# Hymba step, experts' stage: w3 of the next expert split a step ahead, raw weights released by halves, own buffer for raw w2

## The chip, the cores and the metric

One core of a Trainium2 chip runs the whole program. The metric is the device time of one execution in microseconds (us); before the change three runs gave 2269.64, 2272.65 and 2274.97 us (median 2272.65).

## What is computed

One inference step of a one-layer decoder: a mixer (mLSTM heads and chunk-MLP heads) over 2048 prompt rows and 8 sample rows, a hierarchical mixture of experts, and an embedding gate with a final norm. The change touches the experts alone. Each row is routed to 2 of 32 experts; the rows of an expert are gathered and go through a SwiGLU of its own three matrices, 1024x512, 1024x512 and 512x1024 in f32:

```python
def grouped_ffn(xf, expert_idx, weights, w1_l, w3_l, w2_l):
    ...
    counts = jnp.zeros((N_EXPERTS,), jnp.int32).at[e_flat].add(1)
    ...
    def expert_block(args):
        xb, e = args
        return (jax.nn.silu(xb @ w1_l[e]) * (xb @ w3_l[e])) @ w2_l[e]
```

## The kernel before, in words

The program is a row of blocks with a barrier between them. The first ones compute the mixer and the routing (to about 1068 us of the span), the last one the embedding gate (from about 1996 us). Between them stands the experts' block, lines 1997 to 2479, which this is about.

**Steps.** It runs 32 steps, one for each expert, in an order found at run time. A step takes the first 128 rows of its expert. An expert with more rows has a tail, cut into units of 32 rows. The units of expert s+1 are done in step s, which is then called tailed, because they use the raw matrices of s+1 as they were loaded; `each_step` runs two steps without a tail, pairs of a tailed step and one without, then tailed steps, and a last one without. Here 17 experts have tails with 25 units in all (once three, six times two, ten times one), so steps 2 to 25 are twelve pairs, 26 to 30 are tailed and 31 is the last.

**A matrix** is 2 MB and is loaded in two halves of 1 MB by SP (`load`, L2099) into `raw13` (w1 and w3) or into `shared` (w2, which there shares space with the very first w1). ACT rounds each half to `w_hi` (`split`, L2338), and DVE, or POOL for the second half of w1 (`split_w1`, L2174), takes the rest as `w_lo`. Matrix products are then three matmuls: hi*hi, lo*hi, hi*lo. The index m is 0 for w1, 1 for w3, 2 for w2.

**Work of a step on TensorE (PE)**, in this order: H1 (24 matmuls of 128x512 with w1, L2284 to L2286), H3 (24 with w3), the transposes of the next expert's rows and of `hid`, then `down(0)` and `down(1)` (12 matmuls each with w2, L2236 to L2238). In a tailed step each unit has 64 small matmuls with raw w1 and w3 (L2255), a `down(0)` of the step (repeated for each unit), the transposes of `hid_t` and of the next unit's rows, and 32 small matmuls with raw w2 (L2273). A unit needs of DVE two short operations, `up_t` and `hid_t` (L2431, L2433).

**DVE's order** in step s (L2450): `x_halves(s)` (the low part of the gathered rows), w3 and w2 of s, `up` and `hid`, `hidT_lo`, the first half of w1 of s+1, and then the units' `up_t` and `hid_t`. **ACT's order**: w3 of s, the copies of y, w2 of s, tanh, w1 of s+1, `hidT_hi`, `x_halves(s+1)`, the units. **SP's order**: when both low halves of w3 are done, load w3 of s+1; when those of w2 are done, w2 of s+1; at the first matmul of `down(1)` (`tails_done`), w1 of s+2. So in a tailed step the units wait for w3 of s+1, whose loads were issued in the same step.

**The plan of the steps** is worked out by DVE at the end of the block before (L1767 to L1835, `rank_steps` counts its operations). SP and POOL wait for its 30th operation before they load the first expert's w1 (`load_first`) and its list of rows; POOL then gathers the rows.

Of the kernel before, what the change touches and what calls it, by code (L numbers as in the profile page):

```python
# [20 lines left out]
P = 128  # L21
# [44 lines left out]
class Steps:  # L66
# [8 lines left out]
    def do(self, ins):  # L75
        ins.then_inc(self.sem, 1)
        self.n += 1
# [8 lines left out]
def program(nc, a, o):  # L86
    with ExitStack() as whole:
# [31 lines left out]
        ends_of = keep("ends_of", [P, 4], I32)  # L119
# [29 lines left out]
        with ExitStack() as body:  # L149
# [3 lines left out]
            with ExitStack() as mix_scope:  # L153
# [944 lines left out]
                with ExitStack() as two_scope:  # L1098
# [113 lines left out]
                    with nc.Block() as block:  # L1212
                        @block.sync
                        def _(sp_):
# [112 lines left out]
                            sp_.wait_ge(rank_steps, 30)  # L1327
                            expert = sp_.value_load(blk[0:1, 2, 0:1], min_val=0, max_val=NE - 1)
# [111 lines left out]
                        def _(act):  # L1440
# [109 lines left out]
                            routing_exps(NT, NS)  # L1550
                        @block.vector
                        def _(dve):
# [221 lines left out]
                            tl(4)  # L1774
                            dve.tensor_tensor_scan(others, ones[:, 0:NE], tailed, 0.0, ALU.mult, ALU.add).then_inc(rank_steps, 1)
                            tl(5)
                            TT(among, others, tailed, ALU.subtract).then_inc(rank_steps, 1)
                            TS(at_step[:, 0:1], others[:, NE - 1:NE], 2.0, -1.0, ALU.max, ALU.add).then_inc(rank_steps, 1)
                            TS(at_step[:, 1:2], others[:, NE - 1:NE], -1.0, float(NE), ALU.mult, ALU.add).then_inc(rank_steps, 1)
                            tl(8)  # L1780
                            TT(others, number[:, 0:NE], among, ALU.subtract).then_inc(rank_steps, 1)
                            TS(at_step[:, 1:2], at_step[:, 1:2], 4.0, -3.0, ALU.max, ALU.add).then_inc(rank_steps, 1)
                            tl(10)
                            TT(at_step[:, 2:3], at_step[:, 1:2], at_step[:, 0:1], ALU.min).then_inc(rank_steps, 1)
                            tl(11)
# [3 lines left out]
                            tl(14)  # L1789
# [3 lines left out]
                            TS(at_step[:, 6:7], at_step[:, 6:7], 3.0, None, ALU.add).then_inc(rank_steps, 1)  # L1793
                            tl(18)
# [3 lines left out]
                            tl(21)  # L1798
                            TT(at, at, apart, ALU.subtract).then_inc(rank_steps, 1)
                            tl(22)  # L1800
                            TT(at, at, tailed, ALU.mult).then_inc(rank_steps, 1)
                            tl(23)
                            TT(at, at, apart, ALU.add).then_inc(rank_steps, 1)
                            tl(24)
                            TT(placed[0], at.unsqueeze(1).to_broadcast([P, TABLE, NE]), number[:, :].unsqueeze(2).to_broadcast([P, TABLE, NE]), ALU.is_equal).then_inc(rank_steps, 1)
                            tl(25)
                            TT(placed[1], placed[0], number[:, 0:NE].unsqueeze(1).to_broadcast([P, TABLE, NE]), ALU.mult).then_inc(rank_steps, 1)
                            tl(26)
                            dve.tensor_reduce(step_of[:, 0, :], placed[1], AX, ALU.add).then_inc(rank_steps, 1)
                            tl(27)  # L1810
# [186 lines left out]
            with ExitStack() as expert_scope:  # L1997
# [100 lines left out]
                with nc.Block() as block:  # L2098
                    @block.sync  # L2099
                    def _(sp_):  # L2100
# [16 lines left out]
                        def step(s, more):  # L2117
# [654 lines left out]
```

## Time and profile before

| | us |
|---|---|
| median of three runs | 2272.65 |
| the profiled execution | 2279.43 |
| its span, first to last instruction | 2277.8 |
| PE busy | 2070.6 (91%) |
| DVE busy | 1449.4 (64%) |
| ACT busy | 954.0 (42%) |
| POOL busy | 616.6 (27%) |
| experts' block, from the first H1 to the last step's | 1080.7 to 1963.0 |

The page of the profile has the busy time of each engine, and the groups of instructions with their mean duration and with the idle time of the engine before them. The trace behind it answers three further views: who waited for whom (the waits), the instructions in order of time (the timeline), and busy time, granted clock and DMA share of given stretches (the windows). A matmul of 128x512 shows as 0.39 us, but they start every 0.227 us, since they are pipelined.

### The profile page before, as it was taken

What the parts mean: (1) busy time and instruction counts of PE and PEld (TensorE: products, weight loads), DVE (VectorE), ACT (ScalarE), POOL (GpSimd) and SP (SyncE); (2) the same over time, 40 slices, a digit from 0 to 9 for tenths busy, and PEclk for the clock granted to TensorE, in tenths of its full rate; (3) what the DMA queues carried; (4) which work ended last, traced back from release to release, by engine and by line L of the source; (5) the groups of instructions that cost most, each with busy time, mean ns of one, the idle gap of its engine ahead of it and who ended that gap; (6) DMA issues with size and microseconds to landing.
All of it is one profiled execution on the core that took longest, in us unless ns stands there. A gap on an engine that the chain in (4) does not pass through costs nothing. (4 is left out here: it accounts for less than half of the span.)

```text
span 2277.8 us, 36186 instructions
## 1 busy us (share of the span) xinstructions
PE 2070.6 (91%) x11832; PEld 1641.3 (72%) x11833; DVE 1449.4 (64%) x2831; ACT 954.0 (42%) x1547; POOL 616.6 (27%) x612
## 2 busy tenths in 40 slices
PE   6999999999899999992888888998888899789998
PEld 5878888888788888881666666666666666567775
DVE  5788788888566665556666655555566644745554
ACT  4434344444422222321655555555555554523332
POOL 1121110111333333331334323333334313033332
PEclk9999999999999999995899999999999999999999
DMA  7113322242643333322888877777788856644431
GB/s 228 60 64 118 117 91 95 108 163 96 203 102 115 120 120 129 116 71 99 314 290 302 296 255 244 247 261 246 248 300 297 289 202 225 223 163 142 157 136 51
DMA packets 160047, 404.62 MB, mean 178 GB/s; under 512 B 18999, under 2 KB 25711, under 8 KB 159602
## 3 DMA queue, kind: packets, MB, share of 16 engines
q1 hardware_dynamic: 138582, 346.87, 43.3%
q0 software_dynamic: 13504, 37.08, 5.4%
q10 hardware_dynamic: 7908, 20.06, 2.2%
q8 instruction: 23, 0.38, 0.1%
q14 instruction: 30, 0.25, 0.0%
HBM read 333.78 MB, written 88.36 MB: 185 GB/s over the span
## 5 line engine op out<-in xcount | busy, mean ns | idle before, releaser
L2426 DVE TENSOR_TENSOR w_lo<-raw,w_hi 128x2048 fp32r<-128x2048 f32 x99 | 276.1, 2817 | 123.5 <-ACT w_hi L2327 123.4
L249 PE MATMUL bank<-w_hi,mix_x 128*128 128x512 f32 x816 | 334.1, 409 | 10.2 <-DVE w_lo L232 4.3
L251 PE MATMUL bank<-w_hi,mix_x 128*128 128x512 f32 x816 | 324.2, 397 | 0.0
L250 PE MATMUL bank<-w_lo,mix_x 128*128 128x512 f32 x816 | 322.9, 396 | 0.0
L2327 ACT ACTIVATE w_hi<-raw 128x2048 fp32r<-128x2048 f32 x130 | 243.6, 1917 | 49.2 <-issue 26.7
L2284 PE MATMUL bank<-w_hi,x_pair 128*128 128x512 f32 x512 | 202.4, 395 | 13.3 <-DVE x_pair L2418 8.7
L2179 POOL TENSOR_TENSOR w_lo<-raw,w_hi 128x2048 fp32r<-128x2048 f32 x31 | 141.3, 4557 | 259.9 <-ACT w_hi L2327 259.8
L2285 PE MATMUL bank<-w_lo,x_pair 128*128 128x512 f32 x512 | 200.3, 391 | 0.0
L2286 PE MATMUL bank<-w_hi,x_pair 128*128 128x512 f32 x512 | 200.2, 391 | 0.0
L249 PEld LDWEIGHTS bank<-w_hi,mix_x 128*128 128x128 f32 x816 | 156.9, 192 | 42.5 <-issue 4.8
L251 PEld LDWEIGHTS bank<-w_hi,mix_x 128*128 128x128 f32 x816 | 156.3, 192 | 34.8
L250 PEld LDWEIGHTS bank<-w_lo,mix_x 128*128 128x128 f32 x816 | 157.4, 193 | 30.2
L2255 PE MATMUL bank<-raw,xT_t 128*32 128x256 f32 x1600 | 116.6, 456 | 54.2 <-DMA raw<-in_w 54.2
L2426 DVE TENSOR_TENSOR w_lo<-shared,w_hi 128x2048 fp32r<-128x2048 f32 x66 | 148.3, 2288 | 26.0 <-ACT w_hi L2327 24.4
L2236 PE MATMUL bank<-w_hi,hidT_hi 128*128 128x512 f32 x288 | 122.1, 424 | 36.1 <-DVE hidT_lo L2470 19.0
L263 POOL TENSOR_SCALAR stat<-stat 128x4 f32<-128x4 f32 (+3 forms) x67 | 13.5, 202 | 517.7 <-ACT junk L728 273.2
L2255 PEld LDWEIGHTS bank<-raw,xT_t 128*32 128x32 f32 x1600 | 60.8, 130 | 104.3 <-issue 83.1
L2327 ACT ACTIVATE w_hi<-shared 128x2048 fp32r<-128x2048 f32 x66 | 122.7, 1911 | 9.5 <-DMA shared<-in_w 9.5
L2284 PEld LDWEIGHTS bank<-w_hi,x_pair 128*128 128x128 f32 x512 | 96.7, 189 | 39.9 <-DVE w_lo L2426 11.0
L2641 PE MATMUL bank<-w_hi,hT_hi 128*128 128x512 f32 x272 | 113.8, 418 | 2.0 <-DVE hT_lo L2714 2.0
L2238 PE MATMUL bank<-w_hi,hidT_lo 128*128 128x512 f32 x288 | 114.8, 399 | 0.0
L2237 PE MATMUL bank<-w_lo,hidT_hi 128*128 128x512 f32 x288 | 114.6, 398 | 0.0
(367 smaller groups left out, 4252.5 us busy)
## 6 DMA issues: line engine op xcount, KB each, us to landing
raw<-in_w SPq DMA_DIRECT2D x126, 1024.0 KB, 8.9
shared<-in_w SPq DMA_DIRECT2D x66, 1024.0 KB, 10.2
y_dram<-in_x_prompt SPq DMA_DIRECT2D x12, 1472.0 KB, 7.0
xT_dram<-mix_x SPq DMA_DIRECT2D x34, 512.0 KB, 3.5
mix_x<-xT_dram SPq DMA_DIRECT2D x34, 512.0 KB, 4.5
y_dram<-y_sb ACTq DMA_DIRECT2D x32, 512.0 KB, 5.5
shared<-in_w_in SPq DMA_DIRECT2D x24, 512.0 KB, 6.8
small<-in_x_prompt SPq DMA_DIRECT2D x16, 512.0 KB
```

What stands on the lines that cost most here:

```text
L249: pe.matmul(bank[:, :], x_hi[:, k, :], wh[:, k, :], start=(k == 0), stop=False)
L250: pe.matmul(bank[:, :], x_hi[:, k, :], wl[:, k, :], start=False, stop=False)
L251: ins = pe.matmul(bank[:, :], x_lo[:, k, :], wh[:, k, :], start=False, stop=(k == KD - 1))
L2179: pool.tensor_tensor(w_lo[0][:, cols], raw_of(s, 0)[:, cols], w_hi[0][:, cols].bitcast(F32), ALU.subtract).then_inc(w1_lo, 1)
L2236: begun = pe.matmul(Y[n][:, :], hidT_hi[:, k, :], wh[:, k, cols], start=(k == 0), stop=False)
L2238: return begun, pe.matmul(Y[n][:, :], hidT_lo[:, k, :], wh[:, k, cols], start=False, stop=(k == KF - 1))
L2255: ins = pe.matmul(UP_T[q * TAIL:(q + 1) * TAIL, :].rearrange("p (m n) -> p m n", m=2), xT_t[:, k, :], w13[:, :, k, q * P:(q + 1) * P], sta ...
L2284: pe.matmul(bank[:, :], x_hi[:, k, :], wh[:, k, :], start=(k == 0), stop=False)
L2285: pe.matmul(bank[:, :], x_hi[:, k, :], wl[:, k, :], start=False, stop=False)
L2286: ins = pe.matmul(bank[:, :], x_lo[:, k, :], wh[:, k, :], start=False, stop=(k == KD - 1))
L2327: return act.activation(out, in_, ACT.Copy)
L2426: dve.tensor_tensor(w_lo[m][:, cols], raw_of(s, m)[:, cols], w_hi[m][:, cols].bitcast(F32), ALU.subtract).then_inc(signal, 1)
```

## The change

In the experts' block: (1) ACT copies both halves of w3 of s+1, and DVE does `x_halves(s+1)` and the first half of that w3, ahead of the units' loop of step s; DVE does its second half behind the loop. (2) SP loads each half as soon as its own low half is done. w3 and w1 of expert s+2 are both loaded in step s or early in s+1, a step sooner for w3. (3) Raw w2 has a buffer `raw2` of its own. (4) PE waits for w1 and w3 by halves inside H1 and H3, for `hidT_lo` by parts (`down_first`), and ahead of `down(1)` it waits for w1 of s+1 only in a tailed step. At the end of a tailed step it waits for the last `y_t`. (5) The first expert is found by three short operations at the front of the plan and read after 8 of them; SP loads its w1 once POOL's read of its list has landed; ACT rounds the first half of that w1 in the block before. (6) The plan has three large operations ahead of the barrier where it had seven; three more are done in step 0 by DVE (`rows_of_steps`).

```diff
@@ SP and POOL, end of the block before
-                            sp_.wait_ge(rank_steps, 30)
-                            expert = sp_.value_load(blk[0:1, 2, 0:1], min_val=0, max_val=NE - 1)
+                            sp_.wait_ge(rank_steps, 8)
+                            expert = sp_.value_load(ends_of[0:1, 4:5], min_val=0, max_val=NE - 1)
+                            sp_.wait_ge(entry_loaded, 16)
@@ ACT, end of the block before
+                            act.wait_ge(raw_loaded[0][0], 16)
+                            copy(w_hi[0][:, 0:RH], shared[:, 0:RH]).then_inc(hi_ready, 1)
@@ DVE, the plan
+                            STT(apart, tailed, 64.0, number[:, 0:NE], ALU.mult, ALU.add).then_inc(rank_steps, 1)
+                            tl(5)
+                            dve.tensor_reduce(at_step[:, 7:8], apart, AX, ALU.min).then_inc(rank_steps, 1)
+                            tl(6)
+                            TS(ends_of[:, 4:5], at_step[:, 7:8], -1.0, None, ALU.add).then_inc(rank_steps, 1)
...
@@ experts' block
-                raw2 = shared[:, 0:PART]
+                raw2 = eb("raw2", [P, PART])
@@ SP
-                        def step(s, more):
-                            x1 = expert_at(sp_, s + 1)
-                            wait_lo(sp_, s, 1, 1)
-                            load(x1, 1, raw_loaded[1])
-                            wait_lo(sp_, s, 2, 1)
-                            load(x1, 2, raw_loaded[2])
-                            x2 = expert_at(sp_, s + 2) if more else None
-                            sp_.wait_ge(tails_done, s + 1)
-                            if more:
-                                load(x2, 0, raw_next)
-                            else:
-                                load_gate(0)
+                        def step(s, tailed, last=False):
+                            x1 = expert_at(sp_, s + 1)
+                            for c in range(2):
+                                wait_lo(sp_, s, 2, c)
+                                load(x1, 2, c)
+                            x2 = None if last else expert_at(sp_, s + 2)
+                            if tailed:
+                                sp_.wait_ge(tails_done, s + 1)
+                            for m in range(2):
+                                for c in range(2):
+                                    if m or not tailed:
+                                        wait_lo(sp_, s + 1, m, c)
+                                    if last:
+                                        load_gate(m, c)
+                                    else:
+                                        load(x2, m, c)
@@ PE
-                            pe.wait_ge(hidT_lo_ready, 2 * s + 2)
+                        def down_first(s):
+                            ready_down(s)
+                            for k in range(KF):
+                                if k < 2:
+                                    pe.wait_ge(hidT_lo_ready, 2 * s + 1 + k)
+                                down(0, k)
...
-                                for c in range(2):
-                                    wait_lo(pe, s, m, c)
...
+                                    if k % (KD // 2) == 0:
+                                        wait_lo(pe, s, m, k // (KD // 2))
...
-                            if not last:
+                            if tailed:
                                 for c in range(2):
                                     wait_lo(pe, s + 1, 0, c)
...
+                            if tailed:
+                                pe.wait_ge(t_y_in, end + 1)
@@ ACT
                         def step(s, tailed, last=False):
-                            split(s, 1)
...
                                 x_halves(s + 1)
+                            split(s + 1, 1)
                             if tailed:
                                 with act.Fori(first, end) as i:
                                     tail(i, s)
@@ DVE
                         def step(s, tailed, last=False):
-                            x_halves(s)
                             if tailed:
                                 first, end = span(dve, s + 1)
-                            split(s, 1)
+                            if first_step(s):
+                                rows_of_steps()
                             split(s, 2)
...
-                            else:
-                                split(s + 1, 0, (0,))
+                                split(s + 1, 1, signal=gate_lo)
+                                return
+                            split(s + 1, 0, (0,))
+                            x_halves(s + 1)
+                            split(s + 1, 1, (0,))
                             if tailed:
                                 with dve.Fori(first, end) as i:
                                     tail(i)
+                            split(s + 1, 1, (1,))
```

The order of DVE's instructions in a tailed step that is followed by one without a tail, from `hidT_lo` on. `w_lo0`, `w_lo1`, `w_lo2` are the low parts of w1, w3, w2; `bank0` and `bank1` hold the transposed rows; L2477 in the first and L2513 in the second are the units' loop. Before:

```order
L2470 TENSOR_TENSOR hidT_lo<-bank7,hidT_hi 128x384 [waits hidT_hi_ready]
L2426 TENSOR_TENSOR w_lo0<-raw13,w_hi0 128x2048 [waits hi_ready]
L2477 UNCONDITIONAL_BRANCH
L2431 SCALAR_TENSOR_TENSOR up<-tanh_h,bank2 128x128 [waits t_tanh]
L2433 SCALAR_TENSOR_TENSOR up<-up,bank2 128x128 [waits t_up]
L2477 COMPARE_AND_BRANCH
L2418 TENSOR_TENSOR x_pair<-bank0,x_pair 128x512 [waits xe_hi_ready]
L2418 TENSOR_TENSOR x_pair<-bank1,x_pair 128x512 [waits xe_hi_ready]
L2426 TENSOR_TENSOR w_lo1<-raw13,w_hi1 128x2048 [waits hi_ready]
```

With the change:

```order
L2503 TENSOR_TENSOR hidT_lo<-bank7,hidT_hi 128x384 [waits hidT_hi_ready]
L2443 TENSOR_TENSOR w_lo0<-raw13,w_hi0 128x2048 [waits hi_ready]
L2435 TENSOR_TENSOR x_pair<-bank0,x_pair 128x512 [waits xe_hi_ready]
L2435 TENSOR_TENSOR x_pair<-bank1,x_pair 128x512 [waits xe_hi_ready]
L2443 TENSOR_TENSOR w_lo1<-raw13,w_hi1 128x2048 [waits hi_ready]
L2513 UNCONDITIONAL_BRANCH
L2448 SCALAR_TENSOR_TENSOR up<-tanh_h,bank2 128x128 [waits t_tanh]
L2450 SCALAR_TENSOR_TENSOR up<-up,bank2 128x128 [waits t_up]
L2513 COMPARE_AND_BRANCH
L2443 TENSOR_TENSOR w_lo1<-raw13,w_hi1 128x2048 [waits hi_ready]
```

Three operations, both halves of `x_pair` and one of w3, now stand ahead of the units' two.

SP's loads in the loop of the tailed steps at the end. Before:

```order
L2106 DMA raw13<-in_w3 128x4x512
L2106 DMA raw13<-in_w3 128x4x512
L2106 DMA shared<-in_w2 128x2x1024 [waits c_silu]
L2106 DMA shared<-in_w2 128x2x1024
L2106 DMA raw13<-in_w1 128x4x512
L2106 DMA raw13<-in_w1 128x4x512
```

With the change:

```order
L2110 DMA raw2<-in_w2 128x2x1024
L2110 DMA raw2<-in_w2 128x2x1024
L2110 DMA raw13<-in_w1 128x4x512
L2110 DMA raw13<-in_w1 128x4x512
L2110 DMA raw13<-in_w3 128x4x512 [waits c_silu]
L2110 DMA raw13<-in_w3 128x4x512 [waits c_silu]
```

w3, which came first in a step and was for the next expert, now comes last and is for the one after it.

## Rows read from the trace of the kernel before

**Rows 1.** The page: the span.
```profile
span 2277.8 us, 36186 instructions
```
**Rows 2.** Waits of PE (PEld: its weight loads), 1115 to 1990 us: total, times, longest.
```profile
PE bank L2255 <- DMA raw<-in_w: 54.2, 17, 4.7
PE bank L2236 <- DVE hidT_lo L2470: 17.7, 14, 1.3
PE bank L2236 <- DVE w_lo L2426: 17.1, 13, 1.4
...
PEld bank L2284 <- DVE w_lo L2426: 11.0, 17, 1.1
```
**Rows 3.** Windows: us, busy PE, PEld, DVE, ACT, POOL, PEclk, DMA share, GB/s.
```profile
1112.00:1963.00 851.00, 758.79 (x5243) 559.62 (x5242) 499.76 (x409) 457.93 (x488) 276.12 (x139) 0.97 0.75 266
...
1234.40:1257.50 23.10, 19.67 (x131) 14.70 (x133) 16.14 (x11) 10.84 (x11) 11.34 (x6) 0.93 0.95 330
```
**Rows 4.** The page's groups: count, busy, mean ns of one, idle before.
```profile
L2327 ACT ACTIVATE w_hi<-raw 128x2048 fp32r<-128x2048 f32 x130 | 243.6, 1917 | 49.2 <-issue 26.7
...
L2255 PE MATMUL bank<-raw,xT_t 128*32 128x256 f32 x1600 | 116.6, 456 | 54.2 <-DMA raw<-in_w 54.2
```
**Rows 5.** Timeline of PE: start, us; in brackets idle before and its releaser.
```profile
1201.18 5.35 PE L2255 MATMUL bank<-raw,xT_t 128*32 128x256 f32 x64 [3.40 <-DMA raw<-in_w]
...
1229.41 0.47 PE L2236 MATMUL bank<-w_hi,hidT_hi 128*128 128x512 f32 x1 [1.26 <-DVE hidT_lo L2470]
...
1434.17 3.64 PE L2255 MATMUL bank<-raw,xT_t 128*32 128x256 f32 x64
...
1884.60 5.22 PE L2255 MATMUL bank<-raw,xT_t 128*32 128x256 f32 x64 [2.15 <-DMA raw<-in_w]
...
1913.23 3.66 PE L2255 MATMUL bank<-raw,xT_t 128*32 128x256 f32 x64 [1.63 <-DMA raw<-in_w]
```
**Rows 6.** Timeline of DVE and POOL in step 5, one without a tail.
```profile
1216.31 4.49 DVE L2426 TENSOR_TENSOR w_lo<-raw,w_hi 128x2048 fp32r<-128x2048 f32 x2 [7.54 <-ACT w_hi L2327]
...
1225.30 0.68 DVE L2461 SCALAR_TENSOR_TENSOR up<-tanh_h,bank 128x512 f32<-128x512 f32 x1
1226.70 0.75 DVE L2466 SCALAR_TENSOR_TENSOR hid<-up,bank 128x128 f32<-128x128 f32 x2 [0.73 <-PE bank L2286]
1226.92 4.57 POOL L2179 TENSOR_TENSOR w_lo<-raw,w_hi 128x2048 fp32r<-128x2048 f32 x1 [18.09 <-ACT w_hi L2327]
...
1228.70 0.56 DVE L2470 TENSOR_TENSOR hidT_lo<-bank,hidT_hi 128x384 fp32r<-128x384 f32 x1 [0.69 <-ACT hidT_hi L2327]
1229.17 4.47 DVE L2426 TENSOR_TENSOR w_lo<-raw,w_hi 128x2048 fp32r<-128x2048 f32 x1
...
1231.64 2.87 POOL L2161 DMA_INDIRECT shared<-hn_dram,entry  x1
1233.57 1.27 DVE L2418 TENSOR_TENSOR x_pair<-bank,x_pair 128x512 fp32r<-128x512 f32 x2
```
**Rows 7.** L2106, 1234 to 1241 us, four loads of 1 MB: issue to landing.
```profile
DMA to landing us min/median/max: 7.6/10.7/12.4
```
**Rows 8.** Timeline of the entry: plan, gather, first loads, first H1, H1 of step 1.
```profile
1053.24 0.14 DVE L1813 TENSOR_SCALAR ends_of<-at_step 128x1 int32<-128x1 f32 x1
...
1061.62 1.05 POOL L1984 DMA_INDIRECT shared<-hn_dram,entry  x1 [5.96 <-DMA entry<-list_dram]
...
1071.32 2.81 SPq L2106 DMA_DIRECT2D raw<-in_w  x4
...
1080.71 0.80 PE L2284 MATMUL bank<-w_hi,x_pair 128*128 128x512 f32 x1 [8.70 <-DVE x_pair L2418]
...
1112.07 0.39 PE L2284 MATMUL bank<-w_hi,x_pair 128*128 128x512 f32 x1
```
**Rows 9.** Timeline of the end: `up` of step 31, first of the next block.
```profile
1977.87 0.69 DVE L2461 SCALAR_TENSOR_TENSOR up<-tanh_h,bank 128x512 f32<-128x512 f32 x1
...
1996.42 0.19 POOL L2576 COPY yi<-yrow 128x2 int32<-128x2 int32 x1 [45.99 <-POOLq L2098]
```

More of the change, by code:

```diff
@@ L118, in program @@
         blk = keep("blk", [P, 3, TABLE], I32)
-        ends_of = keep("ends_of", [P, 4], I32)
+        ends_of = keep("ends_of", [P, 5], I32)
         yrow = keep("yrow", [P, 2, NTILE], I32)
@@ new lines, in _ @@
+                            tl(29)
+                            TT(placed[1], placed[0], tails.unsqueeze(1).to_broadcast([P, TABLE, NE]), ALU.mult).then_inc(rank_steps, 1)
+                            tl(30)
+                            dve.tensor_reduce(step_of[:, 0, :], placed[1], AX, ALU.add).then_inc(rank_steps, 1)
+                            tl(31)
+                            dve.tensor_copy(blk[:, 0, :], step_of[:, 0, :]).then_inc(rank_steps, 1)
+                            TS(step_of[:, 2, :], number[:, :], at_step[:, 6:7], 0.0, ALU.subtract, ALU.is_ge).then_inc(rank_steps, 1)
@@ L2130, in _ @@
-                        x0, x1 = expert_at(sp_, 0), expert_at(sp_, 1)
-                        end = bounds(sp_)[2]
-                        late_one = sp_.value_load(ends_of[0:1, 3:4], min_val=NE - 2, max_val=NE + 1)
-                        sp_.wait_ge(spare_filled, 16 * SPARES)
-                        load(x0, 1, raw_loaded[1])
-                        load(x1, 0, raw_next)
-                        sp_.wait_ge(lo_ready, 1)
-                        sp_.wait_ge(w1_lo, 1)
-                        load(x0, 2, raw_loaded[2])
@@ new lines, in _ @@
+                        x0 = expert_at(sp_, 0)
+                        for c in range(2):
+                            load(x0, 1, c)
+                        x1 = expert_at(sp_, 1)
+                        for c in range(2):
+                            load(x0, 2, c)
+                        for c in range(2):
+                            load(x1, 0, c)
+                        for c in range(2):
+                            wait_lo(sp_, 0, 1, c)
+                            load(x1, 1, c)
+                        pairs, tails = bounds(sp_)[0:2]
@@ L2141, in _ @@
+                        near_end = sp_.value_load(ends_of[0:1, 3:4], min_val=NE - 2, max_val=NE + 1)
+                        step(0, False)
+                        with sp_.Fori(1, pairs) as s:
+                            step(s, False)
+                        with sp_.Fori(pairs, tails, 2) as s:
                             step(s, True)
-                        step(late_one, False)
-                        wait_lo(sp_, end, 1, 1)
-                        load_gate(1)
-                        sp_.wait_ge(tails_done, end + 1)
+                            step(s + 1, False)
@@ L2146, in _ @@
+                        with sp_.Fori(tails, near_end) as s:
+                            step(s, True)
+                        step(near_end, True, True)
                         sp_.dma_start(w_ple, a["w_ple"][0].rearrange("(k p) n -> p k n", p=P)).then_inc(late_loaded, 16)
@@ L2257, in tail @@
                             ins.then_inc(t_up_mm, 1)
-                            ready_down(s)
-                            for k in range(KF):
-                                down(0, k)
+                            down_first(s)
                             pe.wait_ge(t_rows, 16 * i + 32)
@@ L2306, in step @@
                             else:
-                                ready_down(s)
-                                for k in range(KF):
-                                    down(0, k)
-                            if not last:
+                                down_first(s)
+                            if tailed:
                                 for c in range(2):
@@ L2336, in tail_x, with split @@
                             copy(xT_t[:, :, :], X_T.rearrange("p (k n) -> p k n", k=KD)).then_inc(t_x_in, 1)
-                        def split(s, m):
-                            for c in range(2):
+                        def split(s, m, halves=(0, 1)):
+                            for c in halves:
                                 act.wait_ge(*raw_in(s, m, c))
```

130 lines of the change are left out of this document (66 added, 64 removed).

## The prediction

> **What bounds the kernel now.** I read the page first. The span is 2277.8 us [rows 1], and the change leaves the blocks before and after the experts as they are, but for the plan at the seam. So the windows come next: from H1 of step 1 to H1 of step 31 lie 851 us, in which PE is busy 758.8, DVE 499.8, ACT 457.9, POOL 276.1, and DMA has a mean share of 0.75 [rows 3]. PE bounds this stretch; the reader is to see that about 90 us of it are PE's holes and the rest is matmuls that the change keeps. The waits say what ends the holes [rows 2]: 54.2 us in 17 waits of a unit's first matmul for raw weights, one in each tailed step; 17.7 us in 14 for `hidT_lo` at `down(0)`; 17.1 us in 13 for `w_lo` ahead of `down(1)`; and for `w_lo` inside H1 and H3 11.0 us at the weight loads. Last the timeline, for what a hole does after it: the 64 matmuls of a unit take 5.35 us behind a wait of 3.40, and 3.64 us where no wait is ahead of them [rows 5]. The granted clock falls to its lower level (1.2 GHz) in the long wait and the matmuls pay for it.
>
> Times in a step below are counted from E, the end of H3, which is 0.1 us before `hid` starts [rows 6].
>
> **A. The entry.** The gather of the first rows goes off at 1061.62 [rows 8], because the list is asked for after `ends_of` at 1053.24 [rows 8]. With the change the expert's number comes after eight short operations. The plan begins about 8 us ahead of that row, so its number is there near 1046.6; POOL must still see its last scatter land. I take the gather at 1053.5, that is 8.1 us earlier (bounds: 0, if the scatter or the list is late, and 8.4). SP's loads of w1 now wait for the list and run beside the gather, which I charge with 1.7 us, so the barrier comes 6.4 us earlier. Behind it SP now reads one value and not six before it loads w3; that load stood at 1071.32 [rows 8], 3.6 us behind the barrier at 1067.7, and comes at 0.75. Its halves land some 7 us after issue and the next megabytes every 2.7 to 3.1 us [rows 7]: w3 at 7.7 and 10.4 after the barrier, w2 by 18, w1 of step 1 by 24. In step 0 DVE gets `rows_of_steps`, 5.8 us (two operations of 1.36, a reduction of 2.07 and four short ones in the plan before), right ahead of its w2. That is not hidden: `hid` comes at 26 and `down(0)` at 28 after the barrier. H1 of step 1 then starts 34 to 36 after it, where it was 44.4 (1112.07 [rows 8]). Taking 35: 6.4 + 9.3 = **15.7 us** gained (bounds 5 and 19).
>
> **B. Steps without a tail, 1 and the odd ones from 3 to 25, 13 in all.** The wait for `w_lo` ahead of `down(1)` is taken out: 17.1 us [rows 2]. H1 of the next step is 2.7 us later; its halves must be there by then. DVE's w1 half starts at E+2.7, where `hidT_lo` ends [rows 6]. POOL's w1 half holds it up: today POOL runs 1226.92 to 1231.49 and DVE's half of 2.25 us takes 4.47 [rows 6], that is, it ends 2.2 us after POOL's does. With the change ACT does tanh (0.6) and two halves of 1.92 [rows 4] right behind H1, so POOL starts at E-1.0 and ends at E+3.6. DVE's w1 half ends at E+5.8, `x_pair` (1.27 [rows 6]) at E+7.1, and H1 can start at E+7.65. Further, the first three matmuls of `down(0)` no longer wait for all of `hidT_lo`: 3 x 0.227 = 0.7 a step, 8.8 us. Each hole costs 0.15 to 0.2 more than its idle time, as matmuls overlap: 4 us in all. Together **30 us**. DVE's work in such a step is 5 halves of 2.25, 1.27 + 0.68 + 0.75 + 0.85 and 2.2 of lock, 17 us. PE's step is 48 matmuls (11.05 us with the last one's end) and 7.65, so 18.7: DVE still fits.
>
> **C. Waits in H1 and H3.** DVE's w3 is done by E+11.7 (or behind the units) and H3 of the next step starts at E+13.1 or later. Of the 11.0 us of [rows 2] I count **8 us**, as PE itself stood less than its loads did.
>
> **D. The 17 tailed steps.** Raw w1 and w3 are now issued a step earlier. FIFO order on SP's queue: in a pair w1 and w3 of s+2 go off at E+13 to E+14.5, w2 at E+20 and E+23, w1 and w3 of s+3 at E+32 to E+38. With 5.5 us to the first megabyte and 3.1 for each that follows (the 23.1 us stretch of [rows 3] is one such train of six, at 330 GB/s and a share of 0.95) the last half lands at E+47, and the units want it at E+46.8. It is just in time, so the 54.2 us go. The clock then does not fall: 25 groups of 64 would take 25 x 3.65 = 91.3, and take 116.6 [rows 4], so 25.3 us come back. But a new hole opens. `hid_t` now stands behind `x_pair` and a half of w3 on DVE. For a step with one unit: E+5.8 (w1 half, locked by POOL) + 1.27 + 2.25 + 0.6 = E+9.95. PE gets there at 1.55 (transposes) + 3.6 + 2.85 (`down(0)`) = E+8.0, and waits 1.9. With more units POOL's half comes later, after its second gather, DVE is not locked, and PE waits 1.1. New holes: 10 x 1.9 + 7 x 1.1 = 26.7. After such short waits I take the clock as kept: it stayed up after 1.63 us and fell after 2.15 [rows 5], so 1.9 is between them and this is a choice. A step with one unit then lasts 11.05 + 15.4 = 26.5 us, and a pair 45.2. Sum 54.2 + 25.3 - 26.7 = **52.8 us** (bounds 0, with today's hole and clock kept, and 79.5, with no new hole).
>
> **E. The end.** In step 31 `choices_rows` keeps DVE until `up` at 1977.87, and the next block begins at 1996.42 [rows 9]. w3 is no longer in DVE's way there, and PE's hole shrinks from about 4 us to 1.5: **5 us** with the slower matmuls behind it (bounds 2 and 7).
>
> **At nothing:** the wait for the last `y_t` (done 2 us before), `raw2`, the plan's other arithmetic (17 experts with tails give the same 12 pairs), SP's longer chain of waits (it issues no arithmetic). A later POOL has about 2 us of slack ahead of its w1 half; it is priced in the first rival.
>
> **Sum:** 15.7 + 30 + 8 + 52.8 + 5 = 111.5 us. Against the profiled execution (2279.4) that is 2168; the median of the runs lies 6.8 below it, so the forecast is 2161.
>
> **The lock and a rule about it.** The rows show DVE's operation ending 2.2 us behind POOL's [rows 6], so neither shares with the other. The Trainium skill says the same in "SBUF — State Buffer", under the heading on its two sides: the shared port pair is an exclusive lock and the loser fully blocks. It goes on with a rule that speaks against this change: descriptors of a DMA issued by POOL can't be written while DVE holds the pair. The trace agrees: POOL's gather takes 2.87 us beside DVE's w3 halves and 1.05 where DVE is idle [rows 6, 8]. If the rule bites, the result is the first rival's, 31 us less gain; if it doesn't, the sum stands.
>
> **The rivals.**
> *1. POOL late, and the new hole lowers the clock.* DVE is fuller in the time in which POOL issues its three gathers and lists a tailed step, each gather 1.8 us longer [rows 6, 8]. If that eats POOL's slack and 1.5 us more, its w1 half starts at E+0.5, DVE is locked longer, the hole is 3.4 and the matmuls behind it pay 1.6, as today [rows 5]. In 10 steps with one unit that costs (1.5 + 1.6) x 10 = 31 us: 2192. For it: 1.9 is close to 2.15. Against it: today POOL waits up to 18.09 us for ACT [rows 6]. Chance 0.2.
> *2. DMA is the bound.* 12 MB a pair at 3.85 us each (23.1/6 [rows 3], with the start of a train counted) are 46 us against the 45.2 that I work out for a pair, and the last half of w3 is late as today. Then D gives nothing: 2279.4 - 59 - 6.8 = 2214. For it: a share of 0.95 in the dense stretch. Against it: the mean is 0.75 [rows 3]. Chance 0.07.
> *3. It does not do what it says at the entry.* The gather is held by POOL's scatter, w1 comes behind the list, `rows_of_steps` sits on the path: A gives 0 to 5 and all else holds: 2172 to 2177. Chance 0.1.
> *4. Slower than before: the clock does not come back.* The place is the unit's transposes in the tailed steps. PE stands 1.1 to 1.9 us, and if that leaves the clock at its lower level, each matmul behind it costs 0.427 and not 0.227 (the units show that ratio, [rows 5]). From 33 such matmuls a step on (33 x 0.2 x 17 = 112 us) the gain is gone; through `down(1)` and half of H1 and H3 of the next step too, 40 of them, it is 2161 + 136 = 2297. For it: the falls that the trace has. Against it: after today's longer holes the clock was back within one group. Chance 0.03.
>
> **Numbers.** My forecast of 2161 has a chance of 0.6, with the bounds of A to E on either side from 2146 to 2180; the rivals have 0.2, 0.07, 0.1 and 0.03. The range from 2144 to 2196 takes in the first and third rival and leaves out the second and fourth and little above and below. A measurement of this kernel can tell 0.2% (4.5 us) from no change. Faster 0.95; same 0.01, only by a mix of the second and fourth; slower 0.04.
>
> **What would show it.** In the profile after: no wait of a unit's first matmul for raw weights, all 25 groups of 64 near 3.65; a wait of PE for DVE at the transposes of `hid_t`, 1.9 us in steps with one unit; steps without a tail of 18.7 us and with one unit of 26.5 from H1 to H1; POOL's w1 half beginning ahead of E; H1 of step 1 near 1096. Waits for DMA at L2284's or the units' matmuls would show rival 2, and a clock under 0.95 in the experts' stretch rival 1 or 4.

## The result, and the profile after

The changed kernel takes 2261.32 us (median of five runs, 2259.18 to 2262.87) against 2272.65 for the kernel before (five runs on the same chip): a ratio of 0.995, 95% interval 0.9938 to 0.9962. That is faster by more than 0.2%, but by 11 us where 111.5 were forecast. The profiled execution took 2259.18 (the one of before 2279.43, above its median). First where the time went: the page's span and groups, as [rows 1, 4].

```profile
span 2257.6 us, 36291 instructions
...
L2344 ACT ACTIVATE w_hi<-raw 128x2048 fp32r<-128x2048 f32 x194 | 366.3, 1914 | 75.3 <-DMA raw<-in_w 75.0
...
L2274 PE MATMUL bank<-raw,xT_t 128*32 128x256 f32 x1600 | 122.0, 472 | 63.6 <-DMA raw<-in_w 63.6
```

The window from H1 of step 1 to H1 of step 31, as [rows 3]:

```profile
1099.40:1950.90 851.50, 765.71 (x5242) 563.30 (x5241) 527.14 (x412) 465.41 (x490) 277.99 (x139) 0.95 0.75 266
```

The waits of PE from 1115 to 1990, as [rows 2]:

```profile
PE bank L2274 <- DMA raw<-in_w: 63.6, 17, 5.9
PE bank L2301 <- DVE x_pair L2435: 16.9, 13, 2.0
PE bank L2249 <- DVE hidT_lo L2503: 4.4, 12, 1.2
```

The stretch is as long as before, 851.5 for 851. The waits for `w_lo` are gone, but for 0.4 us at the weight loads, and those for `hidT_lo` fell from 17.7 to 4.4, as forecast. But the unit's first matmul (L2274) waits for raw weights in all 17 tailed steps, and longer: 63.6 us for 54.2. The clock is 0.95 for 0.97 and the groups of 64 take 122.0 for 116.6. A new wait of H1 for `x_pair` (L2301) has 16.9 us. The gain is at the two ends. All line-by-line comparisons are of the two profiled executions. H1 of step 1 starts at 1099.41 for 1112.07, which is 12.7, and from H1 of step 31 to the span's end are 306.7 us for 314.8, which is 8.1 less. The first copy of the next block came 33.4 us behind that H1 [rows 9] and now comes 25.5 behind it (1976.44).

One pair, steps 4 and 5, from one `tails_done` to the next, in four windows:

```profile
1198.60:1215.90 17.30, 17.05 (x80) 13.57 (x79) 8.03 (x8) 11.82 (x13) 3.30 (x1) 1.00 0.92 324
1215.90:1221.00 5.10, 4.07 (x18) 3.09 (x17) 5.10 (x4) 4.43 (x5) 4.74 (x3) 1.00 0.74 271
1221.00:1242.20 21.20, 17.26 (x120) 12.77 (x122) 18.23 (x13) 12.56 (x11) 9.28 (x4) 0.92 1.00 357
1242.20:1248.80 6.60, 6.60 (x68) 4.39 (x58) 3.70 (x4) 1.32 (x4) 0.58 (x1) 1.00 0.14 56
```

The pair lasts 50.2 us. DMA's share is high for three quarters of it and 0.14 in the last 6.6 us: all twelve halves have landed, and the next load waits for `tails_done`. The second window, 0.74, is where step 5 releases raw w1. The timeline of DVE and POOL there, as [rows 6] (E is 1211.89), and behind it PE's at the unit of step 6:

```profile
1212.60 4.61 POOL L2192 TENSOR_TENSOR w_lo<-raw,w_hi 128x2048 fp32r<-128x2048 f32 x1 [17.82 <-ACT w_hi L2344]
...
1214.47 4.88 DVE L2443 TENSOR_TENSOR w_lo<-raw,w_hi 128x2048 fp32r<-128x2048 f32 x1
1219.28 1.27 DVE L2435 TENSOR_TENSOR x_pair<-bank,x_pair 128x512 fp32r<-128x512 f32 x2
...
1237.34 5.35 PE L2274 MATMUL bank<-raw,xT_t 128*32 128x256 f32 x64 [3.93 <-DMA raw<-in_w]
```

POOL's half starts at E+0.7 and not at E-1.0, since ACT waits for the second half of w1: that landed 11.3 us after its issue, sharing the engines with w3's loads issued 0.6 us behind it. DVE's half of 2.25 us is locked to 4.88 and ends at E+7.5, and only then is raw w1 released. SP loads w1 of the step after next at E+7.6. Its first half lands 6.7 us later, the other three by 1237.11, and PE has stood for 3.93 us. The landings of these four, issued 1219.5 to 1225.0:

```profile
DMA to landing us min/median/max: 6.7/10.8/12.1
```

### The profile page after: what moved, and what is told of

Read it like the earlier page. It is cut to its first block and busy times, and to the rows that moved or that the text cites. A ratio compares the mean times of both kernels' runs of the same rounds, so it can differ in the third digit from the quotient of the medians.

```text
span 2257.6 us, 36291 instructions
## 1 busy us (share of the span) xinstructions
PE 2077.3 (92%) x11832; PEld 1644.4 (73%) x11833; DVE 1470.1 (65%) x2839; ACT 957.7 (42%) x1547; POOL 617.7 (27%) x612
## 5 line engine op out<-in xcount | busy, mean ns | idle before, releaser
L2443 DVE TENSOR_TENSOR w_lo<-raw,w_hi 128x2048 fp32r<-128x2048 f32 x163 | 443.5, 2751 | 124.7 <-ACT w_hi L2344 124.7
L2344 ACT ACTIVATE w_hi<-raw 128x2048 fp32r<-128x2048 f32 x194 | 366.3, 1914 | 75.3 <-DMA raw<-in_w 75.0
L2301 PE MATMUL bank<-w_hi,x_pair 128*128 128x512 f32 x512 | 203.3, 397 | 18.9 <-DVE x_pair L2435 18.9
L2274 PE MATMUL bank<-raw,xT_t 128*32 128x256 f32 x1600 | 122.0, 472 | 63.6 <-DMA raw<-in_w 63.6
L2274 PEld LDWEIGHTS bank<-raw,xT_t 128*32 128x32 f32 x1600 | 61.7, 135 | 118.2 <-issue 99.3
L2301 PEld LDWEIGHTS bank<-w_hi,x_pair 128*128 128x128 f32 x512 | 97.5, 190 | 44.7 <-issue 22.3
L877 DVE SCALAR_TENSOR_TENSOR qkT<-qkin,cwt,qkT 128x128 f32<-128x128 f32 x384 | 110.3, 350 | 3.4
L2303 PEld LDWEIGHTS bank<-w_hi,x_pair 128*128 128x128 f32 x512 | 97.4, 190 | 20.7
```

The costliest lines, as they stand in the source:

```text
L2274: ins = pe.matmul(UP_T[q * TAIL:(q + 1) * TAIL, :].rearrange("p (m n) -> p m n", m=2), xT_t[:, k, :], w13[:, :, k, q * P:(q + 1) * P], sta ...
L2301: pe.matmul(bank[:, :], x_hi[:, k, :], wh[:, k, :], start=(k == 0), stop=False)
L2303: ins = pe.matmul(bank[:, :], x_lo[:, k, :], wh[:, k, :], start=False, stop=(k == KD - 1))
L2344: return act.activation(out, in_, ACT.Copy)
L2443: dve.tensor_tensor(w_lo[m][:, cols], raw_of(s, m)[:, cols], w_hi[m][:, cols].bitcast(F32), ALU.subtract).then_inc(signal, 1)
```

## The experiments

All against the changed kernel, whose median was 2261.32. The kernel before was run beside each of them, and its medians there were 2268.9 to 2275.0, so a difference of 6 us or less between two sessions says nothing; the ratio to the kernel before is the safer number, and the changed kernel's is 0.995. "Stretch" is the time from H1 of step 1 to H1 of step 31, 851.5 us in the changed kernel.

**1. Fewer bytes, w2 alone.**

```diff
@@ SP, load: n_ columns are loaded of each row
+                            n_ = ((512, 512, 1024)[m]) // (4 if less else 1)
...
@@ SP, step
-                                load(x1, 2, c)
+                                load(x1, 2, c, True)
```

> This kernel leaves work out: in the steps each half of w2 loads a quarter of its columns (256 KB for 1 MB), so w2 of an expert is wrong; the instructions of all engines stay the same. Per step 1.5 MB less, per pair of steps 9 MB for 12. Theory 'bytes' (in the changed kernel the queue's 12 MB in a pair, 43.6 us of transfer at 3.63 us per MB, bound it): the train is 11 us shorter, the unit's waits for raw weights (63.6 us now) go altogether with the slow matmuls behind them, and the time falls by 60 to 85 us from 2261, to 2176 to 2201. Theory 'chain' (not the bytes but the way from the release of raw w1 over its issue to its landing: w1's second half is slowed by w3 issued right behind it, lands 11.3 us after its issue, makes ACT, POOL and DVE late, and they release raw w1 late): w2 stands ahead of w1 on the queue only by 2 MB that have mostly landed when w1 is issued, so the unit's waits stay above 35 us and the time falls by at most 30, to 2231 to 2261.

Measured: 2256.06 (2250.46 to 2259.11), waits for raw weights 65.7 us. The time is 5 us lower with 3 of a pair's 12 MB left out, but so was the kernel before beside it (2268.91): the ratio is 0.9944 (0.9927 to 0.9962) for 0.995, so no gain is shown. The last w2 of the same stretch lands at 1211.58, and the next load goes off at 1213.61. Between them:

```profile
1212.00:1214.00 2.00, 2.00 (x11) 1.65 (x9) 2.00 (x3) 1.72 (x2) 2.00 (x1) 1.00 0.00 0
```

The queue runs dry (share 0.00) until DVE is done with its half of w1, which takes from 1209.17 to 1213.44 because POOL's half holds it up until 1211.28: the loads end sooner and then wait for the release. So bytes alone do not set the pair.

**2. All the step's loads a quarter.** The same edit for w1, w3 and w2.

> This kernel leaves work out: in the steps every half of w1, w3 and w2 loads a quarter of its columns, so the experts' results are wrong; the instructions of all engines stay the same. It shows what the kernel's time is when no transfer of weights is late. If the rest of my sum holds (steps without a tail 18.7, with one unit 26.5, PE waiting 1.9 us for DVE ahead of the transposes of hid_t, the clock kept), the time is 2150 to 2175. If DVE's new order costs more than I worked out, or the clock stays low for another reason, it is over 2190, with waits for DVE of over 2.5 us a tailed step.

Measured: 2167.39 (2166.37 to 2169.07). The stretch and the waits:

```profile
1096.40:1858.30 761.90, 735.69 (x5242) 552.48 (x5241) 477.22 (x412) 459.93 (x490) 291.64 (x139) 0.99 0.36 112
```

```profile
PE bank L2281 <- DVE up L2451: 22.7, 17, 1.7
```

This is the kernel that I forecast: steps without a tail last 18.66 us (18.7 in the prediction), with one unit mostly 26.38 (26.5; three of the ten last 28), the new hole at `hid_t` is 22.7 in 17 waits (26.7), the stretch 761.9 (851 less B, C and D is 760). PE's and DVE's part of the sum held. What is left over is the transfers, in their bytes or in their times.

**3. The halves swapped.**

```diff
@@ wait_lo: who signals w1's halves
-                    if m == 0 and c == 1:
+                    if m == 0 and c == 0:
@@ POOL, split_w1
-                            cols = slice(RH, 2 * RH)
-                            hold(pool, hi_ready, 6 * s + 2)
+                            cols = slice(0, RH)
+                            hold(pool, hi_ready, 6 * s + 1)
@@ DVE, step
-                            split(s + 1, 0, (0,))
+                            split(s + 1, 0, (1,))
...
```

> POOL takes the first half of w1 and DVE the second; nothing is left out. POOL can start one ACT copy (1.9 us) and one landing (4 to 6 us in tailed steps) sooner, so it is done before DVE wants the port. Theory 'chain': DVE's half is not locked (2.25 for 4.9 us in the steps behind a pair's first), x_pair and the release of raw w1 come 2 us sooner, the waits of H1 for x_pair (16.9 us) go and the unit's waits shrink by 1 to 2 us a step: the time falls by 20 to 50 us, to 2211 to 2241. Theory 'bytes': x_pair's waits go but come back at the unit's wait for raw weights, the time is within 8 us of 2261.

Measured: 2219.16 (2215.95 to 2222.72), ratio to the kernel before 0.9775 (0.9758 to 0.9791); the stretch is 813.1. POOL's half and a pair's two windows:

```profile
1199.53 4.58 POOL L2192 TENSOR_TENSOR w_lo<-raw,w_hi 128x2048 fp32r<-128x2048 f32 x1 [15.66 <-ACT w_hi L2344]
```

```profile
1189.10:1231.70 42.60, 39.24 (x222) 30.12 (x221) 27.01 (x25) 29.25 (x27) 15.42 (x8) 0.96 0.95 351
1231.70:1237.10 5.40, 5.40 (x54) 3.73 (x53) 2.52 (x2) 1.05 (x3) 0.06 (x1) 1.00 0.00 0
```

POOL is done at E+1.8 (E is 1202.34), DVE is not locked, `x_pair`'s waits are gone and steps without a tail mostly last 18.65. Still 52.6 us are spent in the 17 waits for raw weights. The twelve halves now run in one train of 42.6 us, and then DMA stands for 5.4 us until `tails_done`.

**4. w3's loads behind w1's landing**, so that w1's second half has the engines to itself.

```diff
@@ SP, tailed step, ahead of the loads of w3
+                                        for c_ in range(2):
+                                            sp_.wait_ge(raw_next[c_], 16 * s + 32)
```

> In tailed steps SP issues w3 of the step after next only when both halves of w1 have landed, so w1's second half does not share the engines with w3. Theory 'chain': w1's second half lands some 9 us after its issue and not 11.3, POOL and DVE are done with w1 2 us sooner, x_pair's waits (16.9 us) shrink by half, but w3 starts behind a gap of the queue; net -10 to +10 us around 2261. Theory 'bytes': each pause of the queue (about 2 us of start each, 12 or 17 of them) is lost one for one, so it is slower by 15 to 40 us, 2276 to 2300.

Measured: 2281.97 (2275.51 to 2285.11), ratio 1.0052; raw weights are waited for 91.0 us, `x_pair` 14.3. Against the changed kernel's ratio that is 23 us slower. A pause of the queue costs more than the sooner w1 gives. This is the outcome of the "bytes" side: loads behind `tails_done` had no slack either.

**5. DVE's part in tailed steps undone.**

```diff
@@ DVE, step
-                            x_halves(s + 1)
-                            split(s + 1, 1, (0,))
                             if tailed: (units)
+                            x_halves(s + 1)
+                            split(s + 1, 1, (0,))
                             split(s + 1, 1, (1,))
```

> DVE does x_halves and both halves of w3 behind the units, as the kernel before; nothing is left out. It undoes DVE's part of the change in tailed steps. Theory 'chain' with DMA late: hid_t has no hole now (PE is late by DMA anyway), so nothing comes back there; the first half of w3 is not released sooner by DVE than tails_done asks for, and x_pair comes 2 us later than the units: within 10 us of 2261. Rival 'DVE's order costs': 10 to 25 us faster.

Measured: 2259.86 (2249.84 to 2263.17), ratio 0.9924 (0.9903 to 0.9944), which overlaps the changed kernel's; stretch 851.6. With the transfers late it does not matter where DVE does them.

**6 and 7. The other link: SP waits for the last unit's up matmul**, PE's last reading of raw w1 and w3, and not for `tails_done`; once with the swap and once alone.

```diff
@@ SP, tailed step
-                                sp_.wait_ge(tails_done, s + 1)
+                                _, end = span(sp_, s + 1)
+                                wait_lo(sp_, s + 1, 0, 0)
+                                wait_lo(sp_, s + 1, 0, 1)
+                                sp_.wait_ge(t_up_mm, end)
...
```

This is experiment 6; the swap's lines are those of experiment 3. In experiment 7 the two `wait_lo` are not there, and each half of w1 waits for its own low half right ahead of its load, as in a step without a tail.

> The swap of POOL's and DVE's halves of w1 (2219), and with it SP waits in a tailed step for the last unit's up matmul, where PE last reads raw w1 and w3, and not for tails_done, which comes after that unit's down matmul. Nothing is left out. With the swap alone DMA stands idle for 5 to 6 us in each pair until tails_done, then 10 MB at 3.6 us run until the unit's weights are there, 2.9 us late. Theory 'chain' (the late link is the release, not the bytes): w1 and w3 of the step after next go off 8 to 10 us sooner, the idle stretch of DMA fills, the unit's waits (52.6 us) fall under 15, a pair goes from 48.0 to 45 to 46 and the time to 2170 to 2190. Theory 'bytes': 12 MB at 3.6 us are 43 and with the start of a train 48, so it stays within 10 us of 2219.

> Only SP's wait is changed, as in e6, and POOL keeps the second half of w1. Theory 'chain': the pair of 50.2 loses its idle stretch of DMA of 6.6 us at least in part, the burst behind a tailed step no longer is on the path, but the lock of DVE by POOL (4.9 for 2.25) stays: the time falls by 30 to 60 us, to 2200 to 2230. Theory 'bytes': within 10 us of 2261.

Measured: with the swap 2156.95 (2151.86 to 2157.04), ratio 0.947 (0.9455 to 0.9486); alone 2220.47 (2217.99 to 2224.37), ratio 0.9761. The swap alone gives 42 us, the early release alone 41, both together 104 (by the ratios 40, 43 and 109). With both, the stretch and the waits, here to 1950, are:

```profile
1094.10:1844.00 749.90, 731.48 (x5242) 550.84 (x5242) 457.56 (x412) 460.35 (x490) 247.24 (x139) 1.00 0.84 305
```

```profile
PE bank L2283 <- DVE up L2453: 10.1, 15, 0.8
PE bank L2277 <- DMA raw<-in_w: 4.7, 7, 2.0
```

All twelve pairs carry their 12 MB as before, DMA's share is up from 0.75 to 0.84, the clock is at 1.00 and PE is the bound. It was faster than I expected, by 13 us.

**8. The same, w3's first half behind the units.** DVE keeps `x_halves` ahead of them.

```diff
@@ DVE, step, on top of experiment 6
-                            split(s + 1, 1, (0,))
                             if tailed: (units)
+                            split(s + 1, 1, (0,))
                             split(s + 1, 1, (1,))
```

> As e6, and DVE does the first half of w3 behind the units with the second, x_halves stays ahead of them. Nothing is left out. If the hole at hid_t (22.7 us of waits for up where all transfers are small) is worth its time once the transfers are on time, it is 10 to 25 us faster than e6. If w3's first half is then released too late and the transfers are late again, it is 5 to 30 us slower than e6.

Measured: 2141.34 (2138.78 to 2144.95), ratio to the kernel before 0.9412 (0.9398 to 0.9427), the fastest of the study and 5.3% under the changed kernel.

```profile
1097.20:1832.10 734.90, 728.51 (x5242) 551.26 (x5242) 458.62 (x412) 460.07 (x490) 245.36 (x139) 1.00 0.85 310
```

The stretch is 15.0 us shorter than in experiment 6, where the hole at `hid_t` had 10.1 us of waits; it goes, and PE is busy for 728.5 of 734.9. Moving this half behind the units was a part of experiment 5, and gave nothing there.

**9. The first expert's number read late.**

```diff
@@ SP and POOL, end of the block before
-                            sp_.wait_ge(rank_steps, 8)
+                            sp_.wait_ge(rank_steps, 36)
```

> SP and POOL wait for the whole plan (36 operations for 8) before they read the first expert's number, as the kernel before; all else is the changed kernel, nothing is left out. My reading is that the changed kernel's gain lies in the entry (H1 of step 1 12.7 us sooner) and in the last step, and that steps 1 to 30 gained nothing. If so, the entry's larger part goes: 6 to 10 us slower than 2261, 2267 to 2271. If the number comes no sooner by it, or the entry's gain is SP's shorter reading alone, it is within 3 us of 2261.

Measured: 2264.91 (12 runs, 2255.41 to 2274.5), ratio 0.996 (0.9945 to 0.9974), which overlaps the changed kernel's interval. By time alone it is inconclusive. In the traces, counted from POOL's last scatter (1046.37 before, 1047.80 changed, 1044.60 here), H1 of step 1 comes after 65.7, 51.6 and 56.9 us. So by one trace of each, 5 of 14 us are the early number; the other 9 come with edits that both share (the list ahead of w1's loads, SP's shorter reading, the halves). The list is an example: its load took 5.7 us beside w1's in the kernel before and 2.3 ahead of them.

**10. DVE does both halves of w1, POOL none.**

```diff
@@ POOL, split_w1: the tensor_tensor is taken out
@@ DVE, step
                             split(s + 1, 0, (0,))
+                            split(s + 1, 0, (1,), w1_lo)
```

> DVE does both halves of w1, POOL none, so there is no lock and no two engines; nothing is left out. DVE then ends w1 at E+2.7 plus 2 x 2.25, that is at E+7.2, and with POOL as in the changed kernel it ended its one half at E+7.5, locked. If the lock is the link that makes x_pair late (as 'chain' has it), the two cost the same and the time is within 6 us of 2261, x_pair's waits at H1 (16.9 us) stay: POOL's help was worth nothing, and the swap's 42 us come from POOL being done before DVE begins. If the lock is not it (a late DMA is), DVE alone releases w1's second half later and the time is 10 to 30 us slower.

Measured: 2226.12 (2219.11 to 2229.06), ratio 0.9783: 35 us faster, which neither side of the expectation had. I had looked at the end of w1, which is E+6.9 here for E+7.5. The timeline has the reason (E is 1207.57; the two halves are one row):

```profile
1210.15 4.48 DVE L2440 TENSOR_TENSOR w_lo<-raw,w_hi 128x2048 fp32r<-128x2048 f32 x2
```

The first half ends after 2.3 us and is released at E+5.0, 2.6 us sooner than with POOL's help. Two loads of w2 are then still on their way (to E+8.9), so the queue does not run empty, and the last half of w3 lands at E+23.6 for E+25.2. DVE alone is better than DVE with POOL holding the port. The Trainium skill, "SBUF — State Buffer", says that the shared port pair is an exclusive lock under which "the loser fully blocks". The trace agrees (4.88 for 2.25), and the runs add what it can cost: the second engine made the pair of them slower.

**11. Fewer bytes and the swap together**, the edits of experiments 1 and 3.

> This kernel leaves work out: in the steps each half of w2 loads a quarter of its columns, so w2 of an expert is wrong; POOL takes the first half of w1 and DVE the second. Theory 'loop': a pair lasts from tails_done through ten halves of weights to w3, then 11.7 us of a unit and down to the next tails_done. With w2 alone smaller (2256) the queue ran empty before w1 was released; with the swap alone (2219) it ran without a gap for 36.3 us. With both the ten halves take 36.3 less 1.5 MB x 3.6 = 31 us, under the 33.5 that PE needs, the unit's waits fall from 52.6 to under 10 and the time to 2160 to 2180. If the release is still the limit, it stays above 2205.

Measured: 2174.14 (2173.74 to 2175.6), ratio 0.9574. Waits for raw weights are 15.8 us in 9, over the 10 that I expected; 12.8 of them lie in the tailed steps 26 to 30, and only 3.2 in the pairs. The bytes that gave nothing measurable by themselves are worth 45 us once raw w1 is released in time.

**12. DVE does both halves, and SP waits for the up matmul.** Experiment 10 with the edit of experiment 7.

> DVE does both halves of w1 (2226 by itself), and SP waits for the last unit's up matmul and not for tails_done. Nothing is left out. Theory 'loop': with tails_done off the way to the loads the queue works through the whole pair, 43 us for 12 MB against 44.2 that PE needs, so w3 is on time as with the swap: 2160 to 2185, with waits of H1 for x_pair of 8 us left. If POOL's help is needed for the releases, it stays above 2200.

Measured: 2218.34 (2213.69 to 2221.36), a miss by 33 us; its ratio, 0.9761 (0.9738 to 0.9783), overlaps that of experiment 10 and equals that of experiment 7. Raw weights are still waited for 28.3 us in 13 waits, though `tails_done` is off their way. A window in step 5 (E is 1204.56):

```profile
1207.20:1209.70 2.50, 2.42 (x11) 1.99 (x12) 2.50 (x3) 2.50 (x3) 2.43 (x1) 1.00 0.00 0
```

The queue is empty until w1's first half is released at E+5.1; the four loads then need 17.9 us, to E+23.0, and PE has stood for 2.09 us when the unit starts (3.4 in the worst step). The other part of the miss is DVE. With both halves of w1 to do, it comes late to the unit's `up`, as PE's waits from 1115 to 1990 show:

```profile
PE bank L2278 <- DVE up L2448: 20.0, 11, 3.0
```

In experiment 7 these are 5.0 us in 4. In steps 26 to 30, where raw weights are late only once (3.4 us), they are 12.1 us in 4, and the five steps take 167.4 us for 153.9 in experiment 7. H1 waits another 8.1 us for `x_pair`. So taking POOL off w1 takes the lock away and lays its work on DVE, ahead of what PE wants.

## Why the prediction was wrong

**The step that failed is in D:** "With 5.5 us to the first megabyte and 3.1 for each that follows [...] the last half lands at E+47, and the units want it at E+46.8. It is just in time." It treats the release times as given and the train as short. Counted from `tails_done` of the tailed step (E+13 there), it has raw w1 released at 19 us and the last half of w3 landed at 34. The changed kernel has 20.9 and 38.5 (from 1198.65 to 1219.53 and 1237.11), 4.5 us later: 1.9 are the release, 2.6 the four halves behind it, which take 17.6 us where the forecast had 15. Two links lie behind this, and w3 of a pair's tailed step is as late as the later of them says:

- *The loop through `tails_done`.* From its issue point ten halves must land, without a gap 36.3 us (experiment 3, 1189.1 to 1225.4, or 3.6 each), and from that landing to the next `tails_done` it is 11.7 us (1237.11 to 1248.83 in the changed kernel, 1225.4 to 1237.1 in experiment 3). That makes 48.0 for a pair with one unit, which is what experiment 3 shows (1189.1 to 1237.1), where PE needs 44.2 (experiment 6). Three megabytes less break it (experiment 11), or a release that doesn't wait for the unit's down (experiment 6).
- *The release of raw w1 in the step without a tail.* First half issued at E+r, four halves take 17.4 to 18.2 us (18.6 in experiment 10, with both links on), and PE is at the unit by E+20.2 (experiments 6 and 7) to E+21.5 (changed). With r at 7.6 (changed), 6.0 (experiment 7), 5.1 (experiment 12), 5.0 (experiment 10) and 1.9 (experiment 6) w3 lands in step 6 at E+25.2, E+24.1, E+23.0, E+23.6 and E+19.3.

In the changed kernel the first says 1198.65 + 36.3 = 1234.9 and the second 1219.53 + 17.6 = 1237.1: they lie 2.2 us apart, so taking one off leaves the other. This holds for the seven pairs whose tailed step has one unit. They last 50.2 us on average in the changed kernel, 47.6 with the swap, 49.1 with the early release and 44.4 with both. Experiment 7 also tells how much of the step was the release. With the loads off sooner POOL's half of w1 starts where the forecast has it, at E-1.0:

```profile
1205.16 4.57 POOL L2193 TENSOR_TENSOR w_lo<-raw,w_hi 128x2048 fp32r<-128x2048 f32 x1 [16.70 <-ACT w_hi L2345]
```

DVE ends its half at E+5.7 (5.8 forecast), and w3 still lands 3.9 us after PE is at the unit. So the train of 14.8 us, 5.5 + 3 x 3.1, was too short by itself, and the late POOL added to it.

The two links do not give the whole of each size. The stretch is 38.4 us shorter with the swap, 35.3 with the early release and 101.6 with both. In steps 26 to 30 no step without a tail follows, so the second link has no place: they take 167.9 us (changed), 165.4 with the swap, 153.9 with the early release and 145.7 with both. The twelve pairs take 663.0, 628.9, 640.9 and 585.5. I did not work out the five pairs with two or three units.

**A, the entry:** 15.7 forecast, 12.7 seen (14.1 from the last scatter). The mechanism was right. The gather left 7.0 us sooner (1054.64) but landed only 2.75 sooner, since it took 8.6 us beside w1's loads for 4.4; I had charged 1.7 for that.

**B, C:** 30 and 8 us were right as statements on PE (experiment 2, steps of 18.66). They were not gained, because in a pair PE was not what set the time: what was taken out of the step without a tail (21.8 to 19.7 us on average in the pairs with one unit) came back in the tailed one (29.8 to 30.5, where the forecast had 26.5), as the wait for w3 stayed and grew. The prediction's E+5.8 for w1 came to E+7.5, as POOL started at E+0.7; these 1.7 us lie on the second link.

**D:** the 54.2 became 63.6, and the clock term went the other way (122.0 for 91.3; in the fastest kernel the groups take 91.3 to the digit). The new DVE hole was sized well, 22.7 for 26.7, and shows only where transfers are early. The choice about the clock rested on two rows, up after a wait of 1.63 us and down after 2.15, and the runs show that the length of the wait does not tell: in the changed kernel waits of 2.23 to 2.39 us have groups of 3.66 us behind them, in experiment 10 two of 3.11 and 3.12 too, and in experiment 12 one of 1.88 has 5.35.

**E, the end:** 5 forecast, 8.1 seen. PE's wait for `hid` went from 4.2 us to 1.5, as forecast; what gave the other 3 us is not shown.

**Rivals.** The second, DMA as the bound, named the right place with a chance of 0.07, but it kept B and C and so still said 2214. I held DMA's mean share of 0.75 against it; the share is an average over a full stretch and an empty one, and the empty one is itself a link of the loop. The sign that I had named for it, waits for DMA at the units' matmuls, is what the profile shows. The first rival's POOL late did occur, through ACT and the loads and not through its gathers. The fourth rival says that the units show the ratio of 0.427 to 0.227; the rows it names show 5.35 to 3.64, which is 1.47 and not 1.88.

## What to carry to other kernels

When a buffer is released by the work that waits for its refill, there is a loop: write down its length (issue, landing, use, release) beside the engines' own time per turn, and take the larger before any term is added. A mean DMA share well under 1 does not clear DMA; look for the window in which it is 0, and at what the next load waits for. Where two links are nearly equal, each fix alone measures less than its part, and a step that tested as worthless (fewer bytes, or DVE's order) may be worth 15 to 45 us behind the other fixes.

## What the runs showed of the hardware

A load of 1 MB with no other on SP's queue lands in 4.9 to 9.4 us in the experts' stretch (medians of the runs 5.5 to 6.7); in the trains behind it the landings are mostly 2.5 to 5.3 us apart. Four loads issued over 5.5 to 8.6 us, with at most the end of one other ahead of them, took 17.4 to 18.2 us, where I had 14.8, beside gathers of 6.5 to 10 us and stores of y of 7.2 to 8.2. The Trainium skill, "DMA: Bandwidth & Descriptors", section "Queues, rings and completion order", says that an engine goes round robin between the rows it has work for. The trace agrees in that stores issued in the middle of the train (1202.22, landed 1210.68) are not held to its end; no run here separates their share of the 17.6 us.

Beside DVE's subtractions POOL's gather keeps POOL for 2.87 us (changed kernel, 1217.36); where DVE's operation begins 0.5 us behind it, as in experiment 6 (1196.67), it is 0.99.
